# Another order of GpSimd's first expert gathers in a two-layer trunk with PEER retrieval

## The edit

The gathers that open each layer's retrieval get another order; every gather, its place and its waits stay. A pair (U, 16 + j) below is row j of head 1.

```diff
                 for j in range(USLOTS):
                     gather_u(L, 0, 0, j)
-                for j in range(VSLOTS):
-                    gather_v(L, 0, 0, j)
-                    gather_u(L, 0, 0, USLOTS + j)
-                for j in range(USLOTS + VSLOTS, TOPK):
-                    gather_u(L, 0, 0, j)
-                for j in range(VSLOTS - TOPK + LAG):
-                    gather_u(L, 0, 1, j)
+                freed = VSLOTS // Q_GROUPS
+                ahead = [USLOTS + 1 + USLOTS * t for t in range(Q_GROUPS)]
+                for t in range(Q_GROUPS):
+                    for j in range(ahead[t - 1] if t else USLOTS, ahead[t]):
+                        gather_u(L, 0, j // TOPK, j % TOPK)
+                    for j in range(t * freed, (t + 1) * freed):
+                        gather_v(L, 0, 0, j)
+                for j in range(ahead[-1], VSLOTS + LAG):
+                    gather_u(L, 0, j // TOPK, j % TOPK)
                 for j in range(VSLOTS, TOPK):
                     gather_v(L, 0, 0, j)
                     gather_u(L, 0, 1, j - TOPK + LAG)
```

## What the kernel has to compute

```python
def peer_ffn(xn, w_q, subkeys, u_tab, v_tab):
    q = (xt @ w_q).reshape(t, PEER_HEADS, 2, PEER_DKH)
    scores = jnp.einsum('thpk,hpnk->thpn', q, subkeys)
    s_top, i_top = lax.top_k(scores, PEER_TOPK)            # 16 of 128, twice
    ...
    f_s, f_pos = lax.top_k(cand_s.reshape(t, PEER_HEADS, kk), PEER_TOPK)   # 16 of 256
    e_idx = jnp.take_along_axis(cand_i..., f_pos, axis=-1)
    gates = jax.nn.softmax(f_s, axis=-1)
    def block_fn(args):                                    # 128 tokens
        xc, ic, gc = args
        uc = jnp.take(u_tab, ic, axis=0)
        act = gc * jax.nn.gelu(jnp.einsum('cd,ced->ce', xc, uc), approximate=False)
        vc = jnp.take(v_tab, ic, axis=0)
        return jnp.einsum('ce,ced->cd', act, vc)
```

## Baseline

| | us |
|---|---|
| median of 3 runs | 3251.43 (3251.38 to 3251.74) |
| the profiled execution | 3251.64 |
| its span in the profile | 3249.6 |
| PE busy | 2524.0 (78%) |
| DVE busy | 1831.7 (56%) |
| POOL busy | 1446.4 (45%) |
| ACT busy | 592.1 (18%) |
| DMA queue of the gathers, share of 16 engines | 79.6% |
| share of the chain that ended last: U rows landing | 57% |

### Its profile

How to read it: one execution, slowest core, us unless ns; L and a number is a source line. 1 busy time by engine, 2 the same in 40 slices (tenths; PEclk the granted TensorE clock), 3 DMA queues, 4 the chain that set the end, 5 groups by cost and what they waited for, 6 DMA issues and landing times.

```text
span 3249.6 us, 29322 instructions
## 1 busy us (share of the span) xinstructions
PE 2524.0 (78%) x8799; PEld 1454.3 (45%) x8803; DVE 1831.7 (56%) x2780; ACT 592.1 (18%) x1124; POOL 1446.4 (45%) x1229
## 2 busy tenths in 40 slices
PE   8999777777777777777699997777777777777775
PEld 8997633333333333333399875333333333333332
DVE  6522665555555555555567527555555555555545
ACT  4443211111111111110154631111111111111101
POOL 7875343333343333333288753433333433333332
PEclk9999888888888888888899998888888888888888
DMA  7655899999999999999976559999999999999998
GB/s 238 185 182 182 362 415 422 422 422 422 422 422 422 422 422 422 422 422 422 380 225 184 171 193 371 422 422 421 422 422 422 422 422 421 422 422 422 422 422 343
DMA packets 249613, 1203.91 MB, mean 370 GB/s; under 512 B 24405, under 2 KB 108741, under 8 KB 117829
## 3 DMA queue, kind: packets, MB, share of 16 engines
q0 software_dynamic: 147456, 1073.81, 79.6%
q1 hardware_dynamic: 102084, 129.18, 12.5%
HBM read 1200.81 MB, written 2.10 MB: 370 GB/s over the span
## 4 chain that ended last, share of the span: by engine, by line
DMA 58%; PE 28%; issue 8%; DVE 4%; ACT 1%; POOL 0%; POOLq 0%; DVEq 0%; SPq 0%; ACTq 0%
DMA proj<-in_peer_u,experts 57%; PE ps L747 8%; PE ps L520 5%; PE ps L522 5%; PE ps L521 5%; PE ps L682 3%; DVE proj L1360 3%; PE ps L514 1%; DVE proj L1233 0%; PE ps L675 0%; DVE dots L1360 0%; ACT xn L774 0%; POOL vring L462 0%; DMA h<-in_x 0%; PE ps L581 0%
## 5 line engine op out<-in xcount | busy, mean ns | idle before, releaser
L747 PE MATMUL ps<-vring,scratch 128*128 128x512 f32 x3936 | 1771.1, 612 | 683.8 <-ACT scratch L987 676.7
L1360 DVE CUSTOM_DVE_ANT_0 proj<-proj,ps 128x2048 f32<-128x2048 f32 x480 | 1098.0, 2288 | 935.7 <-DMA proj<-in_peer_u,experts 934.7
L747 PEld LDWEIGHTS ps<-vring,scratch 128*128 128x128 f32 x3936 | 770.4, 197 | 1684.2 <-issue 1638.1
L441 POOL DMA_INDIRECT proj<-in_peer_u,experts x512 | 482.1, 942 | 1142.9 <-DVE dots L1360 892.8
L462 POOL DMA_INDIRECT vring<-in_peer_v,experts x504 | 479.5, 951 | 481.2 <-PE ps L747 290.9
L420 POOL TENSOR_TENSOR w_low<-raw,w_high 128x1024 fp32r<-128x1024 f32 x192 | 471.7, 2463 | 127.4 <-ACT w_high L811 126.8
L811 ACT ACTIVATE w_high<-raw 128x1024 fp32r<-128x1024 f32 x192 | 203.9, 1064 | 285.3 <-PE ps L522 285.2
L520 PE MATMUL ps<-zT_high,w_high 128*128 128x256 f32 x896 | 254.9, 285 | 0.0
L521 PE MATMUL ps<-zT_low,w_high 128*128 128x256 f32 x896 | 253.5, 283 | 0.0
L522 PE MATMUL ps<-zT_high,w_low 128*128 128x256 f32 x896 | 253.5, 283 | 0.0
L974 ACT ACTIVATE expo<-below 128x16 f32<-128x16 f32 x32 | 6.9, 215 | 922.3 <-DVE below L1300 922.3
(11 more groups left out here) (178 smaller groups left out, 1594.5 us busy)
## 6 DMA issues: line engine op xcount, KB each, us to landing
raw<-in_ev_w_in SPq DMA_DIRECT2D x64, 512.0 KB, 3.7
raw<-in_od_w_in SPq DMA_DIRECT2D x64, 512.0 KB, 3.7
raw<-in_ev_w_out SPq DMA_DIRECT2D x32, 512.0 KB, 4.3
vring<-in_peer_w_q SPq DMA_DIRECT2D x32, 512.0 KB, 4.8
raw<-in_od_w_out SPq DMA_DIRECT2D x32, 512.0 KB, 4.2
proj<-in_peer_u,experts POOLq DMA_INDIRECT x512, 16.7
vring<-in_peer_v,experts POOLq DMA_INDIRECT x504, 17.9
h<-in_x SPq DMA_DIRECT2D x2, 1024.0 KB, 6.0
```

The lines of the kernel that those rows point to most:

```text
L441: g.indirect_dma_start(out=uslot[j % USLOTS], out_offset=None, in_=peer_u.rearrange("l e d -> (l e) d"), in_offset=bass.IndirectOffsetOnAx ...
L747: last = mm(ps[:, 4 * b + q, :], diag[:, j, :], row[:, q * BANK:(q + 1) * BANK], start=False, stop=False)
L1360: v.tensor_tensor_reduce(out=slot, in0=slot, in1=tokens, scale=1.0, scalar=0.0, op0=ALU.mult, op1=ALU.add, accum_out=dots[:, j:j + 1]).the ...
```

## Timing with the edit

Run time stayed within half a per cent, down by 0.46%.

The changed kernel takes 3235.89 us (median of 6 runs, 3233.85 to 3240.42) against 3251.40 us for the kernel before on the same chip (6 runs, 3248.66 to 3252.50): 15.5 us less, ratio 0.9954, 95% interval 0.9942 to 0.9967. The profiled execution took 3236.97 us, its span is 3234.9 us; that of the kernel before was 3249.6 us, so the two traces differ by 14.7 us.

The account below looks back on a forecast made before the run. Transfers at 422 GB/s were taken to bound each layer's gathers; about 8.8 us in layer 0 and 9.4 us in layer 1 made 18.2 us, of which 90%, 16.4 us, gave 3235 us, range 3230 to 3243.

Parts of the forecast that it names:

- That the transfers bound the gathers, and time won there is kept: First to last gather of each layer: transfers at 422 GB/s set the end, so time won there is kept.
- How much could be had: Head 0 of both layers: about 8.8 us and 9.4 us recoverable; 90% of 18.2 us taken, 16.4 us.
- the slice at 362 GB/s: Layer 0, head 0: one 81.2 us slice of the profile's rate row, said to lack 60/422 of it, 11.6 us.
- 1.2 us ahead of the first gather: Layer 0: part of the missing transfer time lying before the first gather, about 1.2 us, not counted as recoverable.
- Which wait makes which dip: Head 0 of layer 0: transfers said to drop to 255 and 249 GB/s after the 9.2 us holds at V rows 4 and 6.
- That the last product and V row 8 come earlier, and the queue does not run dry before them: Layer 0: head 0's last product ends near 386.5 us, V row 8 goes about 393, opening rows last until 398.5.
- the 22nd row of the queue: Layer 0, new order: the sixteenth U row's place among the transfers, landing near 384 us.
- That DVE keeps up with four U rows in a round of six: Head 0: DVE needs 2.3 us and some routing per row, less than 14.9 us for four in each round.
- The forecast's way to a slower kernel: Head 0: U rows waiting for products hold up V rows, some 2 us in each of six rounds; about 3258 us, chance 0.02.

## Afterwards

### Why the prediction was right

The main cause: GpSimd issues in order. While it stood for 9.2 us at V row 4 and again at V row 6 of head 0, waiting for the query projection to free their places, the transfer queue ran empty although U rows behind them could have gone, and the last product of head 0 came so late that V row 8 met an empty queue once more. The transfers set the end, so these gaps were added to it, in both layers. The new order fills them: the rate behind the hold at V row 6 went from 255 to 417 GB/s and that behind V row 8 from 249 to 424, and the gathers of the two layers take 7.2 and 7.7 us less. With the new order at these two holds alone the kernel took 3234.6 us, all of the gain; with the new order everywhere but there it took 3246.8 us, against 3252.5 us before.

- **That the transfers bound the gathers, and time won there is kept: right.** The busy time of each engine moved by 1.1 us at most, the gathers of the two layers, first to last, take 14.8 us less, and the rest of the span 0.1 us more. The steady rate is 422 GB/s. The Trainium skill, Perfetto Trace Analysis, Roofline, says that where only one core of a pair is active, its transfers are bounded at about 435 GB/s by its 16 DMA engines; the trace agrees, with 422, 97% of that. The forecast saw this rate in about twenty slices of the page for each layer; it is about fifteen, and nothing in its sum hangs on that.
- **How much could be had: the dips were sized rightly, the share that comes back was a guess.** The forecast took 8.8 us in layer 0 and 9.4 us in layer 1 from the missing rate. Behind the filling of the queue 8.7 and 9.4 us were missing, and the changed kernel lacks nothing there (two terms, 11.6 us for the slice at 362 GB/s and 1.2 us ahead of the first gather, should have been 11.5 and 1.0). From the 18.2 us it took 90%, 16.4 us, and gave no reason. Measured were 15.5 us, 85%; that this lies so near is in part luck. Where the rest went stays open. Most of it is lost early: at the first U row of head 3, some 200 us behind the first gather, the changed kernel is 7.5 and 7.9 us ahead in the two layers, and at the last U row 7.2 and 7.7 us.
- **Which wait makes which dip: partly misread.** The forecast put 255 and 249 GB/s behind the holds at V rows 4 and 6. The 255 follows the hold at V row 6, and the 249 the wait at V row 8, which went at 404.8 us. The dip of the hold at V row 4 stands before them, 363 GB/s from 364 to 371 us. All three are gone, so the sum did not suffer.
- **That the last product and V row 8 come earlier, and the queue does not run dry before them: right, with the times 2.7 us too early.** The last product was to end 60.1 us after the first gather and ended 62.8 us after it; V row 8 was to go 66.6 us after it and went after 69.3 us. The forecast took the 22nd row of the queue as landed when the bytes of 22 rows had moved. That row, the sixteenth U row, was there at 388.5 us, 60.3 us behind the first gather; at 401 GB/s the bytes of 23.1 rows had moved by then. It did no harm, since the queue still held rows: with V row 8 held 7.3 and 7.0 us longer in the two layers the kernel lost 9.4 of these 14.3 us, so some 2.5 us a layer are to spare.
- **That DVE keeps up with four U rows in a round of six: right, and it needs the two V rows.** With all 16 U rows ahead of the V rows, products started 3.1 to 3.7 us apart, the rate fell to 359 and 317 GB/s, and the kernel took 3246.2 us, though V row 8 went 9.7 us sooner than with the change.
- **The forecast's way to a slower kernel, V rows starved behind U rows that wait for their products: did not happen.** The forecast put it at 3258 us; by its own terms, six rounds of 2 us, it would have been 3263 us. V rows 4 and 6 went 0.3 us behind the U row before them, at a time when rows still stood in the queue, and the rate stayed at 416 GB/s or more from 338 to 420 us.

A row that meets the queue empty pays its whole way: the least time from issue to landing of a U row is 5.6 us in the changed kernel, against 2.49 us for each row behind others. The Trainium skill, DMA: Bandwidth & Descriptors, Anatomy of one DMA — SWDGE (gpsimd) path, puts a fixed 2.0 us beside bytes/436e3 for one such transfer, which for 1.049 MB is an estimate of 4.4 us. The trace agrees in kind, and its 5.6 us, which also holds the issue, decides.

### What to carry to other kernels

Where an engine issues transfers in order and the transfers bound the kernel, ask of each wait whether the queue still holds work when it ends, not how long it is: a hold of 4.2 us cost nothing, and two of 9.2 us, with the late V row 8 that followed from them, cost some 7.5 us in each layer. Put ahead of such a wait the transfers that can already go, but in the mix in which the consumers free their places: U rows alone fed the queue more slowly than it drains, and the two V rows in six made up for it. What the dips cost can be sized from the rate row of the page: it gave 18.2 us here, and finer stretches 18.1 us. Not all of it need come back, as 14.8 us did in the gathers.

### What had not been expected

With all U rows ahead of the V rows, head 0's V row 8 went almost 10 us earlier than with the change (387.85 instead of 397.56 us), and the kernel was 10.4 us slower. GpSimd then stood 14.84 us ahead of the next U row, and the transfers ran at 423 GB/s in that time: the longest hold cost nothing, and the loss lay before it, at 359 and 317 GB/s, where GpSimd waited only 2 to 3 us for each row.

The two halves of the new order do not add up. Its first two rounds alone bring 5.7 us (3246.78 us against 3252.48 us before), but they add nothing to the late ones: without them, V row 2's hold of 4.17 us included, the kernel took 3234.56 us, no more than the 3235.89 us of the change.
